# Forty modulation tiles: condition vector stationary in four column groups, weights moving, and a selection product that turns the result

**Profile.** How to read it: one execution, slowest core, us unless ns; L and a number is a source line. 1 busy time by engine, 2 the same in 40 slices (tenths; PEclk the granted TensorE clock), 3 DMA queues, 4 the chain that set the end, 5 groups by cost and what they waited for, 6 DMA issues and landing times. The chain is left out here.

```text
span 1985.5 us, 32185 instructions
## 1 busy us (share of the span) xinstructions
PE 1825.2 (92%) x10195; PEld 1469.0 (74%) x10195; DVE 716.8 (36%) x1296; ACT 707.4 (36%) x1241; POOL 234.2 (12%) x372
## 2 busy tenths in 40 slices
PE   6899999999999969879998999989999899998798
PEld 3499889889889959746675776757767576665698
DVE  4536347327427533323215132141221412314321
ACT  2433143134125131254245343443434434344411
POOL 0011001100100100022030120311202112030000
PEclk8999799879878959989899898998999989999799
DMA  8622231231221242333022220222202222021143
GB/s 304 195 65 55 66 118 54 67 116 46 77 86 54 67 140 87 119 99 98 23 66 61 65 83 20 67 62 64 84 19 67 63 63 85 19 69 52 33 119 87
DMA packets 129119, 158.03 MB, mean 80 GB/s; under 512 B 13331, under 2 KB 103986, under 8 KB 129051
## 3 DMA queue, kind: packets, MB, share of 16 engines
q0 software_dynamic: 23776, 73.46, 12.6%
q1 hardware_dynamic: 94330, 70.61, 11.6%
q10 hardware_dynamic: 10944, 12.98, 1.9%
HBM read 127.41 MB, written 29.59 MB: 79 GB/s over the span
## 5 line engine op out<-in xcount | busy, mean ns | idle before, releaser
L1341 PE MATMUL at_psP<-B,w 128*128 128x352 f32 x768 | 253.4, 489 | 16.1 <-ACTq L1488 16.1
L1341 PEld LDWEIGHTS at_psP<-B,w 128*128 128x128 f32 x768 | 154.2, 203 | 102.6 <-issue 31.4
L1326 POOL DMA_DIRECT2D at_vc<-in_cache_v x256 | 139.0, 543 | 275.0 <-issue 275.0
L1065 PE MATMUL op_ps<-op_G_high,op_w_high 128*128 128x352 f32 x384 | 126.3, 329 | 30.4 <-DVE op_G_low L1135 25.6
L574 PE MATMUL gl_psP<-Hh,gl_w_high 128*128 128x352 f32 x384 | 131.9, 344 | 3.3 <-ACT gl_qT L757 1.7
L1350 PE MATMUL at_psP<-w,B 128*128 128x128 f32 (+1 forms) x1152 | 132.4, 275 | 0.0
L1350 PEld LDWEIGHTS at_psP<-w,B 128*128 128x128 f32 (+1 forms) x1152 | 129.6, 183 | 2.7
L574 PE MATMUL gl_psP<-Hl,gl_w_high 128*128 128x352 f32 x384 | 129.0, 336 | 0.0
L574 PE MATMUL gl_psP<-Hh,gl_w_low 128*128 128x352 f32 x384 | 128.5, 335 | 0.0
L1065 PE MATMUL op_ps<-op_G_low,op_w_high 128*128 128x352 f32 x384 | 124.5, 324 | 0.0
L1065 PE MATMUL op_ps<-op_G_high,op_w_low 128*128 128x352 f32 x384 | 124.5, 324 | 0.0
(11 more groups left out here) (252 smaller groups left out, 3342.9 us busy)
## 6 DMA issues: line engine op xcount, KB each, us to landing
at_kc<-in_cache_k SPq DMA_DIRECT2D x256, 64.0 KB, 1.9
at_vc<-in_cache_v POOLq DMA_DIRECT2D x256, 64.0 KB, 2.2
w<-in_w_in_a POOLq DMA_DIRECT2D x24, 512.0 KB, 5.5
gl_wm<-in_ada_w_b POOLq DMA_DIRECT2D x24, 512.0 KB, 4.6
gl_wm<-in_ada_w_kv POOLq DMA_DIRECT2D x16, 512.0 KB, 6.0
su_w<-in_ada_w_a POOLq DMA_DIRECT2D x6, 1024.0 KB, 8.8
su_w<-in_ada_w_a SPq DMA_DIRECT2D x6, 1024.0 KB, 9.9
scr_xT<-B ACTq DMA_DIRECT2D x1, 4224.0 KB, 14.6
```

The lines of the kernel that those rows point to most:

```text
L1065: mm = nc.tensor.matmul(ps[:, u % 2, 0:THIRD], ws[:, b, k, :], thirds(gs[:, k, :])[j], start=(k == 0 and n == 0), stop=(k == KC - 1 and n ...
L1326: pool.dma_start(vc[:, bass.ds(n, 1), :], A["cache_v"][bass.ds(page, 1), :, bass.ds(i, 1), :].rearrange("n p h d -> p (n h) d")).then_inc( ...
L1341: mm = nc.tensor.matmul(psP[:, unit % 2, 0:THIRD], w[name][:, k, :], thirds(src[:, k, :])[unit % 3], start=(k == 0), stop=(k == KC - 1))
```

**Old kernel.**

| | us |
|---|---|
| median of 3 runs | 1984.69 (1982.18 to 1988.51) |
| span of the profiled execution, first to last instruction | 1985.5 |
| TensorE busy in it | 1825.2 (92%) |
| VectorE, ScalarE busy | 716.8, 707.4 (36% each) |
| GpSimd busy | 234.2 (12%) |
| DMA | 158.03 MB, mean 80 GB/s |

**Task.**

```python
mod = jax.nn.silu(c) @ w_ada + b_ada              # c: (9, 1024)
parts = jnp.split(mod, n, axis=-1)                # shift, scale, (gate)
h = rms_norm(x, g) * (1.0 + parts[1]) + parts[0]
```

**Change tried.** The 40 tiles are computed in pairs. An even slot n (`modulate(n)`, n even) waits for both weight buffers and makes the condition vector stationary: `cT` is now padded with zeros to 32 columns, and chunk k goes to output partitions 32*(k%4) to 32*(k%4)+31, that is, to column group k%4 of the array. The 128 weight columns of the tile move. Chunks k and k+4 add up in one group, so psP holds four partial sums of 9 rows (and 23 zero rows each) for 2 x 128 columns. ScalarE copies these 128 x 256 values to `mrow`, waits for its own copy and frees the bank. The odd slot then multiplies: `mrow` stationary (128 x 128), `sel` moving (128 x 9, four identity pieces below each other), which adds the four groups and turns the result to 128 x 9; ScalarE adds the biases of both tiles. Both tiles' weights are requested when the unit of the even slot before is finished. The slot of tile 1 moves from behind tile 0 to behind `levels(0)` and `turn_keys(0)`, and the units of v and of tile 1 are renumbered. In setup POOL zeroes `cT`, VectorE copies cT to strided places and builds `sel` with four small copies.

```diff
+            K["cT"], K["sel"] = sb("cT", [P, KC, 32], c), sb("sel", [P, NC], c)
...
+                nc.gpsimd.memset(cT[:], 0.0).then_inc(s_set, 1)
...
+                        dve.wait_ge(s_set, 2)
+                        nc.vector.tensor_copy(cT[:, :, 0:NC], psM[:, 1, 0:KC * NC].rearrange("p (k c) -> p k c", c=NC)).then_inc(s_cT, 1)
+                        dve.wait_ge(s_id, 16)
+                        for j in range(4):
+                            nc.vector.tensor_copy(K["sel"][32 * j:32 * (j + 1), :], ident[32 * j:32 * (j + 1), 32 * j:32 * j + NC])
...
-        V_UNITS = {(0, 2): 17, (2, 4): 18, (4, 5): 19, (5, 6): 20, (6, 7): 22, (7, 8): 24, (8, 9): 26}
-        M_UNITS = [15, 16, 21, 23, 25, 27, 28, 29, 30, 31]
+        V_UNITS = {(0, 2): 16, (2, 4): 17, (4, 5): 19, (5, 6): 20, (6, 7): 22, (7, 8): 24, (8, 9): 26}
+        M_UNITS = [15, 18, 21, 23, 25, 27, 28, 29, 30, 31]
...
-                        pool.wait_ge(s_proj, i * UNITS + (UNITS + M_UNITS[n - MS] if n >= MS else M_UNITS[n - MS]) + 1)
+                        pool.wait_ge(s_proj, i * UNITS + (UNITS + M_UNITS[n - n % 2 - MS] if n >= MS else M_UNITS[MODS - MS]) + 1)
...
                     def modulate(n):
-                        pe.wait_ge(s_wm[n % MS], 16 * (MODS // MS * i + n // MS + 1))
-                        b = bank(i, M_UNITS[n])
-                        for k in range(KC):
-                            mm = nc.tensor.matmul(psP[:, b, 0:NC], wm[:, n % MS, k, :], K["cT"][:, k, :], start=(k == 0), stop=(k == KC - 1))
-                        mm.then_inc(s_proj, 1)
+                        if n % 2 == 0:
+                            for m in range(2):
+                                pe.wait_ge(s_wm[m], 16 * (MODS // MS * i + n // MS + 1))
+                            b = bank(i, M_UNITS[n])
+                            for m in range(2):
+                                for k in range(KC):
+                                    mm = nc.tensor.matmul(psP[32 * (k % 4):32 * (k % 4) + 32, b, m * P:(m + 1) * P], K["cT"][:, k, :], wm[:, m, k, :],
+                                                          start=(k < 4), stop=(k >= 4))
+                            mm.then_inc(s_proj, 1)
+                        else:
+                            b = bank(i, M_UNITS[n])
+                            pe.wait_ge(s_mrow, MODS // 2 * i + (MROW + n // 2 + 1))
+                            for m in range(2):
+                                mm = nc.tensor.matmul(psP[:, b, m * NC:(m + 1) * NC], mrow[:, m * P:(m + 1) * P], K["sel"][:], start=True, stop=True)
+                            mm.then_inc(s_proj, 1)
...
                     modulate(0)
-                    modulate(1)
                     weights(i, V_TILE + 1)
                     project_v(0, 2)
                     project_v(2, 4)
                     pe.wait_ge(s_x, i + 1)
                     levels(0)
                     turn_keys(0)
+                    modulate(1)
...
                         apart(act, passed["act"])
-                        A_(mod[:, bass.ds(mod_tile(i, n), 1), :].rearrange("p a c -> p (a c)"), psP[:, b, 0:NC], ACT.Identity,
-                           bias=vec[:, bass.ds(mod_tile(i, n), 1)]).then_inc(s_pfree, 1)
+                        if n % 2 == 0:
+                            A_(mrow[:], psP[:, b, 0:2 * P], ACT.Copy).then_inc(s_mrow, 1)
+                            act.wait_ge(s_mrow, MODS // 2 * i + (MROW + n // 2 + 1))
+                            act.sem_inc(s_pfree, 1)
+                            return
+                        for m in range(2):
+                            at = mod_tile(i, n - 1 + m)
+                            last = A_(mod[:, bass.ds(at, 1), :].rearrange("p a c -> p (a c)"), psP[:, b, m * NC:(m + 1) * NC], ACT.Identity,
+                                      bias=vec[:, bass.ds(at, 1)])
+                        last.then_inc(s_pfree, 1)
```

More of the change, by code:

```diff
@@ L94, in build @@
         K["nlam"] = sb("nlam", [P, 1])
-        K["cT"] = sb("cT", [P, KC, NC])
         K["w0"] = sb("w0", [P, KC, P])
@@ L300, in modulations @@
                         for k in range(KC):
-                            mm = nc.tensor.matmul(psM[0:NC, j // 2, (j % 2) * 256:(j % 2 + 1) * 256], cT[:, k, :], w[:, j, k, :],
+                            mm = nc.tensor.matmul(psM[0:NC, j // 2, (j % 2) * 256:(j % 2 + 1) * 256], cT[:, k, 0:NC], w[:, j, k, :],
                                                   start=(k == 0), stop=(k == KC - 1))
@@ L362, in _ @@
                         dve.wait_ge(s_cps, 1)
-                        nc.vector.tensor_copy(cT[:].rearrange("p k c -> p (k c)"), psM[:, 1, 0:KC * NC]).then_inc(s_cT, 1)
+                        dve.wait_ge(s_set, 2)
[3 more added lines that the diff above has]
+                            nc.vector.tensor_copy(K["sel"][32 * j:32 * (j + 1), :], ident[32 * j:32 * (j + 1), 32 * j:32 * j + NC])
                     dve.wait_ge(s_xps, u + 1)
@@ L458, in gla @@
         wm = tile("wm", [P, MS, KC, P])
+        mrow = tile("mrow", [P, 2 * P])
         sst = tile("sst", [P, SB, DV])
@@ L486, in gla @@
         s_wm = [sem(f"w_mod_in{b}") for b in range(MS)]
+        s_mrow, MROW = K["sem"]("su_mod_rows"), 2 * 3
         wkv, wb = A["ada_w_kv"].rearrange("(k p) n -> p k n", p=P), A["ada_w_b"].rearrange("(k p) n -> p k n", p=P)
@@ L747, in _ @@
                 A_(low[:].rearrange("p (j t) -> p j t", j=3), psL[0:RANK, 0:3, 0:THIRD], ACT.Copy).then_inc(s_low, 1)
-                act.wait_ge(s_set, 2)
+                act.wait_ge(s_set, 3)
                 act.sem_inc(s_pfree, 2)
@@ L804, in head @@
                     modulation(0)
-                    modulation(1)
                     act.wait_ge(s_cum, i + 1)
@@ L816, in head @@
                     copy_keys(0)
+                    modulation(1)
                     copy_v(4, 5)
```

**After the run.** Run time went down by 1.8%.

The changed kernel takes 1948.85 us (median of 4 runs, 1946.67 to 1949.83); the kernel before, beside it, 1985.61 (4 runs, 1982.18 to 1988.51). The ratio is 0.9818, 95% interval 0.9803 to 0.9834: 36.8 us faster. The profiled execution has a span of 1947.7 us against 1985.5.

A forecast was written before the change was run, and what follows sets the result against it. TensorE's stream, busy 92% of the span, was taken as the bound. Slot gains of 35.3 us over four heads, less 4 for clock, gave 31 us and 1953 us; own range 1943 to 1965, 8-in-10 range 1934 to 1993.

The forecast's parts named there:

- M6: Seventh of a head's ten tile slots; its end starts the chain to the gl_Am wait in heads 0 to 2: gain 0.
- M7: Eighth slot of a head, behind the gl_Am wait: 3.3 us becomes 0.9 in heads 0 to 2; gain 6.9 in all.
- M8: Ninth slot of a head, at half clock: 3.5 us becomes 2.6; gain 3.6 us over four heads.
- the clock behind the new wait: Clock lost behind a new TensorE wait ahead of the first scores: 1 us a head taken, cost 4 us.
- M9: Last slot of a head, at half clock: 3.5 us becomes 0.9; gain 10.4 us over four heads.
- p: Time of an even slot's 32 passes for two tiles: 1.5 us taken, 47 ns a pass, at least 1.2 us.
- M2 to M5: Third to sixth slots of a head, full clock, scores ready in time: gain 2.9 us a head, 11.8 in all.
- rival (a): Column groups in the even slots do not overlap, p is 3.9 us: 6 us slower, 1991 us; chance 0.24.
- M0 and M1: First two slots of a head, ahead of the first scores, which need gl_x from VectorE: net gain 2.6 us.
- Rival (c): New wait ahead of the first scores keeps the clock down through thin work behind it: 1967 us; chance 0.08.
- Rival (d): 128 moving columns in M8 warm the array, so the 16 passes before M9, and M9, shrink: 1936 us; chance 0.13.

The follow-up runs named there:

- late low part: Changed kernel with VectorE's low part of the next head's q weights moved behind the sample mask: 1926.44 us; same move in the kernel before: 1957.88 us.
- early turn: Changed kernel with tile 1's turn moved from behind the first scores to right behind tile 0's slot: 1942.72 us, ratio 0.9777.

**Why the prediction was right.**

**The bound and the kind of the gain** held: TensorE's stream was the limit, and what left it left the time. The sign was right and 1948.85 lies in the range of 1943 to 1965; the gain came out 5 us larger than forecast. That the miss is so small is in part luck: the pair passes, M0 to the scores, M6, M7, M8 and the clock behind the new wait gave 14 us more than their terms, while the sample products and the setup, for which the sum had nothing, took 9 back. Of the four signs named in advance two came (the gl_Am waits of 3.6 us, now 3.9; M7 and M9 under 1 us) and two did not (a start every 40 to 55 ns, it is 32; a wait for B of 2 to 3.5 us four times, it is 1.6 twice).

**p, the pair pass.** I took 1.5 us and put the lower bound at 1.2, from loads and moves of 32 columns that start every 37 ns (on all 128 rows, by the earlier trace rows, not on 32 as I wrote). It is 1.02. The bound was none: the pitch of one small operation is not the floor of another's. This is 3.9 of the 4.4 us by which M2 to M5 and 2.9 of the 3.0 by which M8 were too small (at half clock a pass takes 58 ns, 1.87 us in all, where I took 2.6). Choosing by the overlap in the attention scores rather than by the 121 ns row was right, and rival (a) fell with it: one group takes 113 ns, as the 121 suggested, four take 32. The rule cited from the Trainium skill (TensorE: Matmul & The Clock Gate, "The mechanism"), that a load overlaps a running matmul only when its row group differs, is contradicted by the trace: all four groups use all rows here, a load lasts 121 ns in the mean, and passes with a load each start every 32 ns. Its 2.38x for three column groups ("Measured speedup vs the span model") was the right kind of figure; four groups here give 113/32 = 3.5x over a pair, and 109/27 = 4.0x inside it.

**M0 and M1** came out at 3.3 for 2.6, by the reason given (the scores cannot start sooner), but I had one wait of 1.7 us or more where there are two: 2.26 for gl_w_low ahead of V, which I had not looked for, and 1.60 for B in heads 0 and 2. Both were hidden under the 4.3 us of the old M0 and M1. In heads 1 and 3 half clock behind the first wait stretches V's work by the 1.6 us that the second would have lasted.

**The clock behind the new wait.** I charged 4; 0.3 came, in a row that ran at full clock. That is not because the clock held: behind the wait of 2.1 to 2.3 us ahead of V it fell in two heads of four, but there V's work had the wait for B to lose first. Between the scores and the sample products of the changed kernel it stayed full up to gl_Am's wait. Rival (c) did not happen in the changed kernel, and did once with the pairs doubled.

The loss of clock came elsewhere, where I had charged nothing: at the sample products behind M7. They take 22.1 us before, and 27.2 to 28.1 in six of the seven profiles with four groups and the early low part (26.3 with nine columns). With the late low part they take 19.5 in the kernel before and 25.7 to 26.6 in the three changed ones. In the earlier trace rows M7's 3.42 us of dense loads stand between the wait and these products, the first 16 of which then ran at full clock. The kernel before, head 0:

```profile
231.71 1.92 PE L701 MATMUL gl_psO<-gl_ec,gl_sst 128*128 128x4 f32 x16 [0.85 <-ACT B L826]
```

Now they take 3.55. With 0.71 us of turn in M7's place the clock is not back by then. Of M7's 7.4 us, 6.5 are given back so. That the loss comes with the change is shown by these profiles; that it is the shorter M7 is an inference from the order of the rows. With one group and with two M7 is nearly the same turn (0.95 us at half clock), yet these products took 24.2 and 25.8, so what runs ahead of M7 counts too, and no run changed M7 alone.

**M6 and M7.** The gl_Am waits stayed (3.90 for 3.61), as forecast, and gl_Am's end in head 3 became late by 1.16 us where it had been just in time. M6 gained 1.7 for 0: 1.0 in heads 0 to 2 together, where the wait behind it grew by 0.3 each, and 0.7 in head 3, which is not bound by it. (M7's own term was 3 x 2.2 = 6.6, not 6.7.)

**M8 and M9.** M9's 10.4 came as 10.2; its copy lies under L726. Rival (d) did not happen: 1.86 us of dense moving left the clock at 0.50 in all four heads. What it described did happen where M8 lasted longer: behind 3.2 to 3.6 us of such passes L726 took 3.8 to 4.3 us in ten of twelve heads (the two-group kernel, pairs twice, M8 twice), behind 5.0 to 5.5 us in four of four. Behind the old M8, 3.51 us with 9 columns moving, it took 7.1 in all eight heads of the two kernels without the change.

**The setup.** The first gate projection starts 2.5 us later in this profile, which I had put at nothing. In the two profiles of kernels without the change it starts at 125.0 and 124.9, in the twelve with it between 124.6 and 127.5, most above 126. By the end of the setup proper the changed kernel is 2.0 us late (89.3 for 87.3): 0.9 of it stands at the start of L301's first 64 passes, behind the landing of x, and 1.2 in these passes, 16.9 us for 15.7. The kernel with M8 twice has the same setup and ends it at 86.8, ahead of both, with 15.7 us for these passes. So its instructions can run without the delay, as was expected of the second run of the changed kernel; whether they make it more frequent is not shown.

**Open** stay the surplus of the early turn, what decides in which heads the clock comes back after 3.6 us, and why profiles of nearly equal kernels differ by up to 6 us in the heads.

**What to carry to other kernels.**

Where a thin operand (here 9 columns) is moved past full weight loads, turn the product round: thin side stationary, the parts of the sum spread over the column groups (here two of eight chunks to each of four), and a selection product adds and turns it in one go; four groups cost less than a third of one (1.02 us against 3.61), and two tiles, turn included, 1.4 us instead of 3.4. Price the slots by who waits at their place: ahead of another engine's chain the saving turns into a wait (here 3.9 us a head behind M0), so list every semaphore that the next instruction takes, not only the last chain. And look at the stalls that the change leaves alone: moving one VectorE instruction of 1.23 us out of the chain to gl_Am gave 23 to 26 us, two thirds of what the whole change gave; part of that was clock, and the wait alone would have given 8 to 11.

**What the chip showed that was not expected.**

- Passes that load 32 columns and move 128, f32, start every 32 ns with four column groups, 58 with two, 113 with one at full clock; at half clock 58 with four. Inside, they start in fours, twos or singly, each time 109 ns from one such start to the next.
- Useless work can pay for itself: with 64 passes instead of 32 in M8, 1.7 us more at half clock, the granted clock behind it was 0.95 instead of 0.50 and the 16 passes took 3.3 us less; so, or nearly so, in seven of the eight heads where it was done.
- Taking out work at half clock can slow what follows: with M7 cut from 3.3 to 0.7 us (and the slots ahead of it shorter) the sample products behind it went from 22.1 to 27.9 us. Which of the shorter slots did it is not shown.
- The same wait for B, 1.95 us in head 1 and 1.94 in head 2 of pairs twice, was followed by half clock in one (scores 2.79) and by full clock in the other (1.83). So was the wait of 2.26 us for gl_w_low in heads 1 and 0 of the changed kernel.
